# Attention steps of the first layer reordered, some loads moved to another queue, late weight blocks requested one pick sooner

## The diff under test

Step 0 comes before the rests of quarters 0 and 1 of block 4 (`KF`) on VectorE, and before the rounding of quarters 2 and 3 as it did. In step 4 TensorE does the values of earlier head pairs before the logits. `mixT` 0 comes after step 9 instead of before it, and the first four chunks of the first half of the output projection follow step 10 together. The two halves of the turned x are requested from ScalarE's queue instead of SyncE's. Blocks ("in", 1, 0) and ("in", 1, 2) are loaded as two halves of 1 MB, the second from ScalarE's queue when the output projection's halves are done. The late blocks wait for one pick less.

```diff
--- before.py
+++ after.py
@@ -92,6 +92,8 @@
 
 PIECEWISE = [KD, VD]
 
+HALVED = [BLOCK["in", 1, 0], BLOCK["in", 1, 2]]
+
 H_SPLIT = [(0, tt, half) for half in range(2) for tt in range(TT)]
 
 
@@ -169,12 +171,12 @@
 FIRST = [("squares",), ("root",)] + split(1, 0, 1) + [("in", KD, 0), ("in", KD, 1), ("f",), ("both", VD, 0), ("rope", KD, 0)] + split(1, 2)
 FIRST += [("rope", KD, 1), ("fT",), ("lam",), ("abs",)] + split(1, 3) + [("logs",), ("both", VD, 1)] + split(2, 0) + [("in", VD, 0)]
 FIRST += split(2, 1, 2, 3) + [("log",), ("in", VD, 1), ("T", KD, 0), ("T", KD, 1)] + split(3, 0, 1) + [("in", QD, 0), ("rope", QD, 0)]
-FIRST += [("begin", QF, 0)] + split(3, 2, 3) + [("exp table",), ("T", QD, 0), ("masks",)] + split(4, 0) + [("in", QF, 0)] + split(4, 1)
-FIRST += roundings(4, 2, 3) + [("step", 0)] + rests(4, 2, 3) + [("cum",), ("begin", KF, 0), ("step", 1), ("in", KF, 0), ("T", QF, 0)]
+FIRST += [("begin", QF, 0)] + split(3, 2, 3) + [("exp table",), ("T", QD, 0), ("masks",)] + roundings(4, 0) + [("in", QF, 0)] + roundings(4, 1)
+FIRST += [("step", 0)] + roundings(4, 2, 3) + rests(4, 0, 1, 2, 3) + [("cum",), ("begin", KF, 0), ("step", 1), ("in", KF, 0), ("T", QF, 0)]
 FIRST += roundings(5, 0) + [("step", 2)] + rests(5, 0) + [("begin", KF, 1), ("T", KF, 0)] + roundings(5, 1, 2) + [("bias",), ("step", 3)]
 FIRST += rests(5, 1, 2) + [("in", KF, 1), ("begin", VF, 0), ("T", KF, 1)] + roundings(5, 3) + [("step", 4)] + rests(5, 3) + [("in", VF, 0), ("step", 5)]
-FIRST += [("begin", VF, 1), ("step", 6), ("in", VF, 1), ("step", 7), ("step", 8), ("mixT", 0), ("step", 9)]
-FIRST += [("outs", 0, 0, 2), ("step", 10), ("outs", 0, 2, 4), ("mixT", 1), ("outs", 1, 0, 2), ("outs", 0, 4, C), ("outs", 1, 2, C)]
+FIRST += [("begin", VF, 1), ("step", 6), ("in", VF, 1), ("step", 7), ("step", 8), ("step", 9)]
+FIRST += [("mixT", 0), ("step", 10), ("outs", 0, 0, 4), ("mixT", 1), ("outs", 1, 0, 2), ("outs", 0, 4, C), ("outs", 1, 2, C)]
 
 
 PART_ENDS = [[4, 8] + [8 * n for n in range(2, 2 * PEER_HEADS - 4)] + [PICKS[0]], [2, 8, 12, PICKS[1]]]
@@ -446,6 +448,7 @@
         fold_ready = sem("fold_ready")
         w_piece = {(b, q): sem(f"w_piece{b}_{q}") for b in PIECEWISE for q in range(QUARTERS - 1)}
         w_full = [sem(f"w_full{s}") for s in range(RING + HI_RING + 1)]
+        w_half = {n: sem(f"w_half{n}") for n in HALVED}
         mm_done = sem("mm_done")
         mm_out = sem("mm_out")
         sq_done = sem("sq_done")
@@ -546,9 +549,6 @@
             sp.dma_start(gain_rows, gains[0:DEPTH].rearrange("k d -> (k d)").unsqueeze(0)).then_inc(gain_in, 16)
             sp.dma_start(cf[:], consts).then_inc(consts_in, 16)
 
-            def load_turned(half):
-                sp.dma_start(x_first[:, half].rearrange("p a c t -> p (a c t)"), x_t[half]).then_inc(x_t_in[half], 16)
-
             def load_block(n):
                 if PLACE[n] == IN_SLOTS:
 
@@ -557,13 +557,12 @@
                     sp.wait_ge(mm_done, LAST_USE[BEFORE[n]] + 1)
                 if n in PIECEWISE:
                     for q in range(QUARTERS):
-                        if n == KD and q % 2 == 0:
-                            load_turned(q // 2)
                         cols = slice(q * C * COLS // QUARTERS, (q + 1) * C * COLS // QUARTERS)
                         sp.dma_start(block_place(n)[:, cols], w[n][:, cols])\
                             .then_inc(w_piece[n, q] if q < QUARTERS - 1 else w_full[PLACE[n]], 16)
                     return
-                sp.dma_start(block_place(n), w[n]).then_inc(w_full[PLACE[n]], 16)
+                cols = slice(0, C * COLS // 2 if n in HALVED else C * COLS)
+                sp.dma_start(block_place(n)[:, cols], w[n][:, cols]).then_inc(w_full[PLACE[n]], 16)
 
             load_block(0)
             sp.dma_start(xo[:], x[0:P, :]).then_inc(x_in[0], 16)
@@ -585,7 +584,7 @@
 
                     assert LAST_USE[BEFORE[n]] == J["in", VF, 1]
                     sp.dma_start(keys[:, 0], keys_t[0]).then_inc(keys_in, 16)
-            sp.wait_ge(pick_used, used_events(LAST_PICK - 2))
+            sp.wait_ge(pick_used, used_events(LAST_PICK - 3))
             for n in LOAD_ORDER[LATE_BLOCK:]:
                 load_block(n)
             sp.wait_ge(h_done, 1)
@@ -763,7 +762,13 @@
                     for half in range(2):
                         bank = bank_of("out", l, half)
                         copy(xo[:, half * COLS:(half + 1) * COLS], bank).then_inc(mm_out, 1)
-                all_squares(2 * l + 1, [lambda half=half: act.wait_ge(mm_out, J["out", l, half] + 1) for half in range(2)])
+
+                def out_added(half):
+                    if l == 0:
+                        load_half(HALVED[half])
+                    act.wait_ge(mm_out, J["out", l, half] + 1)
+
+                all_squares(2 * l + 1, [lambda half=half: out_added(half) for half in range(2)])
 
             def experts(l):
 
@@ -834,6 +839,14 @@
                             act.wait_ge(sq_done, 2 * tt + half)
                         src = (xo, x_rest)[tt]
                         squares(src[:, half * COLS:(half + 1) * COLS], tt and 2 * DEPTH + 1, half)
+
+            def load_half(n):
+                act.wait_ge(mm_done, LAST_USE[BEFORE[n]] + 1)
+                cols = slice(C * COLS // 2, C * COLS)
+                act.dma_start(block_place(n)[:, cols], w[n][:, cols]).then_inc(w_half[n], 16)
+
+            for half in range(2):
+                act.dma_start(x_first[:, half].rearrange("p a c t -> p (a c t)"), x_t[half]).then_inc(x_t_in[half], 16)
 
             def spread_gain(n):
                 act.wait_ge(gain_spread, n + 1)
@@ -1316,6 +1329,8 @@
             def weights(*at):
                 n = BLOCK[at]
                 pe.wait_ge(w_full[PLACE[n]], 16 * LOADS[n])
+                if n in HALVED:
+                    pe.wait_ge(w_half[n], 16)
                 return rows_of_w(n)
 
             def turn(bank, blocks):
@@ -1444,7 +1459,7 @@
                     pe.wait_ge(mm_out, J["in", b, tt] + 1)
                 turn(bank_of("T", b, tt), [qk[b, tt][:, c * P:(c + 1) * P] for c in range(4)]).then_inc(mm_done, 1)
 
-            def attention_step(k):
+            def step_logits(k):
                 if k == 0:
                     pe.wait_ge(masks_ready, 1)
                 if k in (0, DIFF_HEADS):
@@ -1467,6 +1482,8 @@
                     for m, rows in enumerate(own):
                         ins = pe.matmul(o[:, m, :], q_pad[rows, k, m, :], k_t[rows, k, :], start=False, stop=True, skip_group_check=True)
                     ins.then_inc(logits_done, 1)
+
+            def step_values(k):
                 u = k - LEAD
                 if 0 <= u < PAIRS:
                     if u < DIFF_HEADS:
@@ -1495,6 +1512,14 @@
                                             p_t[:, u % 2, (m * TT + kb) * P:(m * TT + kb + 1) * P],
                                             v[:, kb, at + m * n:at + (m + 1) * n], start=(kb == 0), stop=(kb == TT - 1))
                     ins.then_inc(pv_done, 1)
+
+            def attention_step(k):
+                if k == DIFF_HEADS:
+                    step_values(k)
+                    step_logits(k)
+                else:
+                    step_logits(k)
+                    step_values(k)
 
             def begin_copies(half):
```

## What the kernel has to compute

```python
def mixer_fox_diff(h, ...):                       # layer 0
    qa, ka, va, fa, qd, kd, vd = jnp.split(h @ w_in, offs, axis=-1)
    out_a = forgetting_attention(qa, ka, va, log_sigmoid(fa + f_bias))
    p = softmax(q1 @ k1) - lam * softmax(q2 @ k2) # differential heads, rope on q and k
    out_b = rmsnorm(p @ vd, subln_gain) * (1.0 - lam_init)
    return jnp.concatenate([out_a, out_b], axis=-1) @ w_out

def peer_ffn(h, w_q, sub_keys, u, v):             # both layers
    s = jnp.einsum('phcd,hckd->phck', h @ w_q, keys)
    sv, si = lax.top_k(s, 16)                     # per head: 16 + 16 keys, then 16 experts
    top_s, top_pos = lax.top_k(cand, 16)
    act = gelu(jnp.einsum('phkd,pd->phk', u[experts], xb))
    return jnp.einsum('phk,phkd->pd', softmax(top_s) * act, v[experts])

x = x + mixer(rmsnorm(x)); x = x + peer_ffn(rmsnorm(x))   # twice, then a last rmsnorm
```

## The kernel as it stood

| | |
|---|---|
| median of 3 runs | 692.42 us (691.3 to 693.38) |
| the profiled execution | 696.82 us, its span 694.6 us on core 5, the slowest |
| spans of the 8 cores | 681.8 to 694.6 us |
| PE, DVE, ACT, POOL busy | 70%, 53%, 36%, 25% |
| bytes moved, mean | 217.93 MB, 314 GB/s |
| the chain that ended last | DMA 39%, PE 32%, DVE 13%, issue 8%, ACT 6% |
| first gather issued | 126.0 us |
| last gather of layer 0 landed | 537.3 us |
| first gather of layer 1 issued | 580.5 us |

### Profiler output for the unedited kernel

One profiled execution on the slowest core, in us unless ns is written; L12 is line 12 of the kernel. 1 busy time (PEld: TensorE's weight loads), 2 busy tenths in 40 slices (PEclk: granted clock), 3 DMA queues, 4 the chain that ended last, 5 costly groups with the idle time before them and its releaser, 6 DMA issues.

```text
span 694.6 us, 6147 instructions; the slowest of 8 cores (681.8 to 694.6 us)
## 1 busy us (share of the span) xinstructions
PE 484.1 (70%) x1871; PEld 243.3 (35%) x1871; DVE 369.3 (53%) x954; ACT 252.2 (36%) x704; POOL 176.5 (25%) x173
## 2 busy tenths in 40 slices
PE   8999989378676687686786595396665888433332
PEld 4786665243332332332332342132221644101000
DVE  3778423774653653753744743833433427838444
ACT  4797331223343243242242343332322441524222
POOL 1000000324233233243242243142320003252530
PEclk9999989689989989989999989889999995555555
DMA  8996898999999999999999999999999999999994
GB/s 220 334 326 224 259 323 248 269 335 336 329 306 326 335 326 316 331 326 324 326 334 330 334 331 333 337 311 328 339 341 316 294 327 335 331 332 339 343 334 164
DMA packets 29074, 217.93 MB, mean 314 GB/s; under 512 B 3313, under 2 KB 3825, under 8 KB 6001
## 3 DMA queue, kind: packets, MB, share of 16 engines
q0 software_dynamic: 23184, 167.78, 72.5%
q1 hardware_dynamic: 5762, 49.70, 22.9%
q10 hardware_dynamic: 96, 0.07, 0.0%
HBM read 217.40 MB, written 0.13 MB: 313 GB/s over the span
## 4 chain that ended last, share of the span: by engine, by line
DMA 39%; PE 32%; DVE 13%; issue 8%; ACT 6%; POOL 1%; SPq 0%; ACTq 0%; DVEq 0%; POOLq 0%
DMA slots<-uv,route 36%; PE ps_lg L1602 15%; DMA ring<-w 3%; PE ps_mm L1410 2%; PE ps_mm L1349 2%; ACT L806 1%; PE ps_mm L1355 1%; PE ps_mm L1352 1%; ACT diag L815 1%; PE ps_lg L1597 1%; POOL slots L636 1%; PE ps_mm L1533 1%; ACT gates L808 1%; DVE route L1153 1%; DVE route L1156 1%
## 5 line engine op out<-in xcount | busy, mean ns | idle before, releaser
L1602 PE MATMUL ps_lg<-slots,diag 128*128 128x512 f32 x508 | 260.4, 654 | 128.7 <-ACT diag L815 128.7
L1183 DVE SCALAR_TENSOR_TENSOR product<-slots,h_rows 128x1024 bf16<-128x1024 f32 x160 | 194.3, 1226 | 236.4 <-DMA slots<-uv,route 236.3
L636 POOL DMA_INDIRECT slots<-uv,route x159 | 169.5, 1066 | 444.1 <-PE ps_lg L1602 261.1
L1602 PEld LDWEIGHTS ps_lg<-slots,diag 128*128 128x128 f32 x508 | 97.5, 205 | 284.0 <-ACT diag L815 193.5
L806 ACT ACTIVATE gates<-dots 128x1 f32<-128x1 f32 x160 | 32.3, 202 | 252.6 <-DVE product L1183 252.2
L1597 PE MATMUL ps_lg<-slots,diag 128*32 128x256 f32 x256 | 31.9, 611 | 60.6 <-ACT diag L815 60.6
L815 ACT ACTIVATE diag<-cf,gates 128x128 f32<-128x128 f32 (+1 forms) x158 | 61.2, 388 | 5.2
L808 ACT ACTIVATE gates<-gates,route 128x1 f32<-128x1 f32 x159 | 47.3, 297 | 5.2
L1597 PEld LDWEIGHTS ps_lg<-slots,diag 128*32 128x32 f32 x256 | 6.9, 139 | 86.1 <-ACT diag L815 86.0
L987 DVE TENSOR_TENSOR w_lo<-ring,w_hi 128x1024 fp32r<-128x1024 f32 x24 | 28.7, 1222 | 8.4 <-ACT w_hi L670 8.1
L670 ACT ACTIVATE w_hi<-ring 128x1024 fp32r<-128x1024 f32 x24 | 24.6, 1053 | 4.6 <-DMA ring<-w 4.5
(11 more groups left out here) (234 smaller groups left out, 510.6 us busy)
## 6 DMA issues: line engine op xcount, KB each, us to landing
ring<-w SPq DMA_DIRECT2D x13, 2048.0 KB, 13.2
ring_behind<-w SPq DMA_DIRECT2D x5, 2048.0 KB, 20.0
ring<-w SPq DMA_DIRECT2D x8, 512.0 KB, 13.7
slots<-uv,route POOLq DMA_INDIRECT x161, 17.0
keys<-keys_t SPq DMA_DIRECT2D x2, 1024.0 KB, 15.1
slots<-w SPq DMA_DIRECT2D x1, 2048.0 KB, 14.8
h_t<-x_t SPq DMA_DIRECT2D x2, 512.0 KB, 7.9
xo<-x SPq DMA_DIRECT2D x1, 512.0 KB, 12.7
```

The source lines that it names most:

```text
L636: pool.indirect_dma_start(out=slots[:, s * 2 * D:(s + 1) * 2 * D], out_offset=None, in_=uv[l], in_offset=bass.IndirectOffsetOnAxis(ap=idx[ ...
L1183: dve.scalar_tensor_tensor(out=product[:, k % 2, :], in0=slot(i)[0], scalar=1.0, in1=h_rows[:], op0=ALU.mult, op1=ALU.mult, accum_out=dots ...
L1602: ins = pe.matmul(ps_lg[:, half, :], diag[:, i % DIAGS, :], slot(i)[1][:, half * COLS:(half + 1) * COLS], start=(k == 0), stop=(k == last))
```

## Timing with the edit

About level: a run takes 0.47% more time than it did.

The changed kernel takes 697.18 us (median of 7 runs), the kernel before 693.01 us beside it (median of 7): a ratio of 1.0047 with a 95% interval from 1.0024 to 1.007, so slower by about 3.3 us.

What follows compares the result with a forecast made beforehand. Time up to the first gather was taken as set by layer 0's mixer chain, then by gathers at full DMA load. Terms 1.0 + 1.4 + 0.6 + 0.3 + 0.8 = 4.1 us gave 688.3 us, between 685.5 and 692.0.

Steps and rivals of the forecast that it cites:

- the maximum of step 0 fits into VectorE's idle time: Layer 0's mixer, step 0: the maximum fits into VectorE's 2.31 us idle ahead of the first rest; gain 1.0 us.
- moving the turn of the mixed rows behind step 9 uses TensorE's idle 1.46 us: Layer 0's mixer: step 9, ready behind the turn, runs in TensorE's idle time before it; gain 1.4 us.
- the clock would stay up: Chunks behind the turn: without the idle stretch TensorE keeps its clock; up to 1.2 us, half taken, 0.6 us.
- the turned x on a second queue lets the weights come sooner: Kernel start: the first weights are requested one issue sooner; estimated gain 0.3 us.
- a pick sooner fills 1.8 us of empty DMA time: End of layer 0: late blocks fill most of the empty DMA time, delaying the last gathers a little; 0.8 us net.
- a change ahead of the gathers moves all of them by about as much: Layer 0: a shorter mixer chain lets the whole row of gathers start and end sooner by about that much.
- step 4's new order and the halves on ScalarE's queue are worth nothing: Step 4's logits still wait for the 0.60 us copy, and the halves move the same bytes: no gain from either.
- The strongest way to a slower time: Loads delay layer 0's end by a block's 3 us, chain gain lost to weight waits: 695 us; slower chance 0.08.

## Review

### Why the prediction was wrong

The prediction was a gain of 4.1 us, to 688.3 us, from five terms; the kernel became slower by 3.3 us (ratio 1.0047). The cause is three parts of the change together: the late weight blocks requested one pick sooner, the turn of the mixed rows moved behind step 9, and the loads of the turned x moved to ScalarE's queue. With all three put back the cores spanned 678.0 us in the mean, with the whole change 682.0 and in the kernel before 679.3, all on one chip (cores with a mean granted clock above 0.86). The largest single delay in the traces is the early request's: it put weight traffic beside the last gather of layer 0, whose way from issue to dot product (VectorE's first use of its rows) grew from 16.95 to 19.05 us in the mean of the cores. Two costs ahead of the gathers, 1.4 us at the start and 1.5 us at the turned mixed rows, more than ate the 1.1 us that step 0 gave.

Point by point:

- That the maximum of step 0 fits into VectorE's idle time, worth 1.0 us, was right. From step 0's to step 1's first product it took 5.96 us before and 4.86 after, in the mean of the cores.
- That moving the turn of the mixed rows behind step 9 uses TensorE's idle 1.46 us, worth 1.4 us, failed at the claim that step 9 was ready. Its values need a copy that VectorE does only behind the same norm for which the turn waited. On core 0 they started at 96.61 us, 0.15 us after the end of that copy, and the turn at 97.52, which is 7.97 us behind step 7's first product, where it was 6.57 us before. TensorE's wait stayed as it was, 1.52 us, and the turn now also came behind the values. With this order put back alone the stretch from step 0 to the end of the output projection's first half took 57.86 us and not 59.32, and two kernels traced on the same chip with the changed order took 59.38 and 59.87. So a gain of 1.4 us was forecast, and a cost of 1.5 us measured.
- That the clock would stay up, worth 0.6 us, came out the other way. On core 0 the granted clock was 1.00 between 98 and 102 us before and 0.50 after; in the 6 us ahead of that TensorE was busy for 4.08 us before and 3.81 after. In the kernel before three of the 8 cores had kept the upper clock here, in the changed kernel none did, and core 5, from which the prediction was made, was not one of the three. The prediction also took each row of four records for four chunks; it is two, which changes no term.
- That the turned x on a second queue lets the weights come sooner, worth 0.3 us, had the wrong sign. The two loads of 512 KB were requested at once beside the first piece of weights, and the first rounding started at 11.81 us and not at 10.44. With these loads put back alone it was 10.12 us. The Trainium skill, "DMA: Bandwidth & Descriptors", section "Issuing engines are not separate DMA queues", says that transfers started from several engines run on the same 16 DMA engines and interleave, so that only issue time is saved; the trace agrees that the second queue won no time, as the first weights came 1.4 us later and not sooner.
- That a pick sooner fills 1.8 us of empty DMA time for 0.8 us net failed at the words "a little" for what it takes from the last gathers. The empty time was filled, but with the request 3 us sooner relative to the last gather (12.3 us behind its issue, before 15.3) the weights also moved 1.31 MB while the last gather was in flight on core 4, before 0.28 MB, and everything in layer 1 waits for that gather. The Trainium skill, "DMA: Bandwidth & Descriptors", section "Queues, rings and completion order", has each DMA engine take turns between the queues that have work; the trace agrees, with 20.4% of the DMA share for SyncE's queue in that time and 7.2% before.
- The longer wait also idled TensorE, so that the first products of layer 1 ran at the lower clock on some cores: 5.79 us on core 4 where they took 3.69, and 0.7 us in the mean. The prediction had no term for it. In exchange the weights were out of the way sooner, and from the first to the last gather of layer 1 it took 88.54 us and not 89.90: 1.4 us given back. From the last gather of layer 0 to the last of layer 1 the early request so cost 1.6 us net in these two traces (2.1 at the gather, 0.9 from there to layer 1's first gather, 1.4 given back), where a gain of 0.8 us was forecast.
- That a change ahead of the gathers moves all of them by about as much held for half of it in the two traces: the first gather was 1.69 us later, the last of layer 0 0.84 us.
- That step 4's new order and the halves on ScalarE's queue are worth nothing was right as far as seen: with only these and step 0's order kept, the cores spanned 678.0 us in the mean, against 679.3 for the kernel before; the 1.3 us between them are about what step 0 gave.

The strongest way to a slower time had been named, loads on one more queue and a pick sooner that delay the first and the last gathers, with 0.08 for any slower outcome and 695 us as its time. The delay of the last gather is what happened, at 2.1 us of the 3 us that were put on it; the mixer's chain lost its gain to the order of its own items and to the later first weights, and not to a wait for the late weights.

How sure is the ranking of the three parts? It is open. By the ratios, which go by the slowest core, the late request stands first: alone in the kernel before it gave 1.0039 (1.001 to 1.0068) on one chip and 1.0014 (0.9993 to 1.0035) on another, where the order of the mixed rows alone gave 1.0009 (0.9989 to 1.0028). The changed kernel without the late request still had 1.0023 (0.9997 to 1.0049), without the order 1.0023 (1.0001 to 1.0045), without the moved x 1.0011 (0.9983 to 1.0039), and these do not rank them. By the mean span of the cores the order stands first: alone it added 1.3 us on one chip and 3.0 us on another, the late request alone 1.3 and 1.0 us; and with the order put back 1.0 us of loss was left, with the moved x put back 2.2, with the late request put back 2.6, as much as the whole change had on another chip (2.7). Estimated from the scatter between executions, the 95% intervals of these differences reach 0.7 to 1.9 us to either side. So each cost is shown in the traces as a delay at its place, and together they make the loss, but no run separates the late request from the order as the larger part. The moved x was never run alone in the kernel before. What also stayed open is how much of a delay ahead of the gathers reaches the end.

### What to carry to other kernels

Empty DMA time right behind the last transfer of a stage is no room for a prefetch that is issued before that transfer has landed: what counts is the bytes that then run beside the transfer on which the next stage waits. Before an item is moved into an engine's idle time, follow all of its waits, also those for buffers and for copies of another engine, to where that engine does them in its own order. The granted clock fell here behind waits of a microsecond or two on some cores of an execution and not on others, so a reorder should be read on several cores and not on one. And when a change has several parts of a microsecond each, put all of them back together first: here that gave the clearest answer, while the single parts stayed within each other's intervals.

### What the runs showed of the hardware

- In the six profiled executions with the early request the last gather's way from issue to dot product was 18.16 to 19.64 us in the mean of the cores, with 0.97 to 1.37 MB in SyncE's queue moved in that time; in the five with the later one it was 16.38 to 17.25 us, with 0.09 to 0.14 MB.
- The clock fell without any long idle time of TensorE: on core 0 of the changed kernel its longest wait ahead of the fall was 1.52 us, and values that took 0.84 us on the chain before took 1.84. Cores with the same work differed: between 90 and 94 us of the kernel before TensorE was busy for 2.65 us on core 1 and for 2.66 on core 6, and from 94 to 96 us the granted clock was 0.52 on core 1 and 1.00 on core 6.
- The 8 cores of one execution differ: before, the output projection's chunks ran at the full clock on some cores (10.17 us from the first chunk to the end of the first half on core 0) and partly at the lower on others (11.54 us on core 1).
